# From chunk 2 on, both norms' rows are transposed by DMA instead of by TensorE in a hybrid decoder block

**Profile.** How to read it: one execution, slowest core, us unless ns; L and a number is a source line. 1 busy time by engine, 2 the same in 40 slices (tenths; PEclk the granted TensorE clock), 3 DMA queues, 4 the chain that set the end, 5 groups by cost and what they waited for, 6 DMA issues and landing times.

```text
span 2931.5 us, 50681 instructions; the slowest of 8 cores (2918.7 to 2931.5 us)
## 1 busy us (share of the span) xinstructions
PE 2771.7 (95%) x15366; PEld 1323.2 (45%) x15366; DVE 1808.1 (62%) x3886; ACT 1357.1 (46%) x2234; POOL 383.9 (13%) x746
## 2 busy tenths in 40 slices
PE   3469799999999999999999999999999999999997
PEld 1234344444444444444444444444444444444443
DVE  2656757667575666757566675756667475666653
ACT  4365343544545354454535445453544545354442
POOL 0021110202002020200202020020202002020101
PEclk9779999999999999999999999999999999999999
DMA  9989855544545554454545445455544545555354
GB/s 281 322 277 312 248 168 155 166 143 141 173 140 173 155 166 144 141 173 140 173 155 166 144 141 173 140 173 155 166 144 141 173 139 175 155 166 151 116 151 140
DMA packets 188168, 502.35 MB, mean 171 GB/s; under 512 B 21568, under 2 KB 21824, under 8 KB 187904
## 3 DMA queue, kind: packets, MB, share of 16 engines
q1 hardware_dynamic: 163584, 412.33, 47.0%
q0 software_dynamic: 24320, 86.78, 8.0%
HBM read 443.45 MB, written 55.57 MB: 170 GB/s over the span
## 4 chain that ended last, share of the span: by engine, by line
PE 88%; DMA 5%; issue 2%; ACT 2%; DVE 2%; SPq 0%; POOL 0%; DVEq 0%; ACTq 0%; POOLq 0%
PE ps L641 20%; PE ps L657 20%; PE ps L677 20%; PE ps L550 15%; PE ps L623 7%; DMA sb_fT<-ada_w_l 2%; PE ps L527 2%; PE ps L583 1%; PE ps L598 1%; PE ps L560 1%; DMA sb_wdn<-wdn_bf 1%; PE ps L536 1%; ACT sb_hTm L731 1%; PE ps L606 0%; DVE sb_a1b L1027 0%
## 5 line engine op out<-in xcount | busy, mean ns | idle before, releaser
L677 PE MATMUL ps<-sb_wdn,sb_fT 128*128 128x512 bf16 x2816 | 677.8, 381 | 2.1 <-DMA sb_wdn<-wdn_bf 1.8
L641 PE MATMUL ps<-sb_hTf,sb_wsu 128*128 128x512 bf16 x2816 | 665.3, 380 | 8.2 <-DVE sb_a1b L1027 5.0
L657 PE MATMUL ps<-sb_hTf,sb_wsu 128*128 128x512 bf16 x2816 | 663.5, 379 | 0.0
L1017 DVE SCALAR_TENSOR_TENSOR sb_a1b<-ps,sb_pack,sb_a1b 128x511 f32<-128x511 f32 x352 | 263.0, 747 | 408.0 <-ACT sb_a1b L795 407.9
L550 PE MATMUL ps<-sb_hTm,sb_wsi 128*128 128x512 bf16 x2176 | 503.2, 380 | 9.5 <-ACT sb_wsi L710 4.6
L657 PEld LDWEIGHTS ps<-sb_hTf,sb_wsu 128*128 128x128 bf16 x2816 | 275.7, 98 | 332.9 <-issue 2.6
L641 PEld LDWEIGHTS ps<-sb_hTf,sb_wsu 128*128 128x128 bf16 x2816 | 271.7, 98 | 323.9 <-issue 16.9
L677 PEld LDWEIGHTS ps<-sb_wdn,sb_fT 128*128 128x128 bf16 x2816 | 258.6, 98 | 301.8 <-issue 37.0
L795 ACT ACTIVATE sb_a1b<-ps,sb_pack 128x512 f32<-128x512 f32 x352 | 270.8, 769 | 176.3 <-PE ps L641 175.3
L550 PEld LDWEIGHTS ps<-sb_hTm,sb_wsi 128*128 128x128 bf16 x2176 | 212.9, 98 | 269.7 <-issue 16.4
L692 ACT ACTIVATE sb_junk<-sb_xin 128x1024 bf16<-128x1024 f32 x192 | 202.3, 1054 | 204.6 <-DVE sb_xin L1001 162.5
(11 more groups left out here) (125 smaller groups left out, 2676.4 us busy)
## 6 DMA issues: line engine op xcount, KB each, us to landing
sb_wsu<-wup_bf SPq DMA_DIRECT2D x660, 256.0 KB, 2.9
sb_wdn<-wdn_bf SPq DMA_DIRECT2D x150, 512.0 KB, 3.7
sb_wsi<-ws_bf SPq DMA_DIRECT2D x135, 512.0 KB, 3.5
out<-sb_xin POOLq DMA_DIRECT2D x64, 512.0 KB, 4.1
sb_xin<-x POOLq DMA_DIRECT2D x52, 512.0 KB, 8.1
sb_xin<-w_up_l SPq DMA_DIRECT2D x24, 512.0 KB, 10.4
wup_bf<-sb_wsu POOLq DMA_DIRECT2D x44, 256.0 KB, 7.8
sb_xin<-w_down_l SPq DMA_DIRECT2D x22, 512.0 KB, 6.9
```

What stands on the lines that cost most here:

```text
L641: ins = e.matmul(ps[t % 2][:, :], lhsT=wsu[n % NWU][:, 0, kc, :], rhs=hTf[:, kc, :], start=kc == 0, stop=kc == 7)
L657: ins = e.matmul(ps[2 + j % 2][:, :], lhsT=wsu[n % NWU][:, 1, kc, :], rhs=hTf[:, kc, :], start=kc == 0, stop=kc == 7)
L677: ins = e.matmul(ps[tt][:, :], lhsT=fT[:, j, tt * 128:(tt + 1) * 128], rhs=wdn[w % NWD][:, j - DB[b][0], :], start=j == 0, stop=j == NJ - 1)
L1017: e.scalar_tensor_tensor(out=a[:, 1:T], in0=gate[:, 0:T - 1], scalar=fw[:, j, 1:2], in1=a[:, 1:T], op0=ALU.mult, op1=ALU.add).then_inc(dv_ ...
```

**Old kernel.**

- time, median of 3 runs: 2927.8 us (2927.43 to 2928.68)
- profiled execution: 2933.06 us
- its span, slowest core: 2931.5 us (cores 2918.7 to 2931.5)
- TensorE busy: 2771.7 us, 95%
- VectorE busy: 1808.1 us, 62%
- ScalarE busy: 1357.1 us, 46%
- GpSimd busy: 383.9 us, 13%
- DMA moved: 502.35 MB, mean 171 GB/s
- granted TensorE clock: 0.982 on average

**Computes.**

```python
D_MODEL = 1024; BATCH = 8; SEQ = 8192; D_FF = 2816; D_IN = 2304; D_MIX = 1024

def rms_norm(x, g):
    y = x * lax.rsqrt(jnp.mean(x * x, axis=-1, keepdims=True) + EPS)
    return y * g

def reference(x, c, ...):
    mod = silu(c) @ ada_w + ada_b
    sh1, sc1, g1, sh2, sc2, g2 = jnp.split(mod, 6)
    h = rms_norm(x, norm1_g) * (1.0 + sc1) + sh1         # norm 1, scale and shift
    proj = h @ w_in + b_in
    q, k, v, gb, gc, xs = jnp.split(proj, ...)
    y_attn = sliding_window_attention(rope(q), rope(k), v, sinks)   # window 128
    y_conv = gc * causal_dwconv3(gb * xs, conv_w)
    y = concat([rms_norm(y_attn, ga), rms_norm(y_conv, gc_)])
    x = x + g1 * (y @ w_o)
    h = rms_norm(x, norm2_g) * (1.0 + sc2) + sh2         # norm 2, scale and shift
    gate, val = jnp.split(h @ w_up, 2)
    f = silu(causal_dwconv3(gate, ffn_conv_w, ffn_conv_b)) * val
    x = x + g2 * (f @ w_down)
    return rms_norm(x, final_norm_g)
```

**Patch.** For chunks 2 to 15 TensorE's transposes of both norms are left out. Instead SyncE issues, for each tile of 128 rows, a transposing DMA that writes `xn`'s rows as columns straight into `hTm` (norm 1) or `hTf` (norm 2), as soon as VectorE has scaled the tile and the input tile is free. ScalarE waits until all four tiles of the chunk have landed and then applies scale and shift in place, SBUF to SBUF. VectorE's next write of `xn` waits for the DMAs of norm 2 in place of TensorE's transposes. Chunks 0 and 1 stay as they were.

```diff
--- before.py
+++ after.py
@@ -29,6 +29,8 @@
 NB = len(DB)
 ATT = 17
 WO_FROM = 12
+T1_DMA = 2
+T2_DMA = 2
 A_KIND = ["q", "q", "q", "q", "k"] + ["xs", "gb", "gc"] * 4
 ROPE_AT = {4: 0, 7: 1, 10: 2, 13: 3, 16: 4}
 
@@ -303,6 +305,8 @@
 
         pe_ada = sem("pe_ada")
         pe_n1 = sem("pe_n1")
+        d_t1 = sem("d_t1")
+        d_t2 = sem("d_t2")
         pe_n2 = sem("pe_n2")
         pe_win = sem("pe_win")
         pe_ss = sem("pe_ss")
@@ -511,7 +515,7 @@
                                            rhs=w[:, kc, :], start=kc == 0, stop=kc == 7)
                     ins.then_inc(pe_ada, 1)
                 elif kind in ("t1", "t2"):
-                    if t == 4:
+                    if t == 4 or c >= {"t1": T1_DMA, "t2": T2_DMA}[kind]:
                         continue
                     p = t
                     if kind == "t1":
@@ -717,19 +721,19 @@
                         continue
                     p = t - 1
                     if kind == "t1":
-                        bank, hT, ac, sh, done = N1_BANK[p], hTm, a1c, modc[:, 0:8], ac_h1
-                        q.wait_ge(pe_n1, 4 * c + p + 1)
+                        bank, hT, ac, sh, done, by_dma = N1_BANK[p], hTm, a1c, modc[:, 0:8], ac_h1, c >= T1_DMA
+                        q.wait_ge(*((d_t1, 64 * (c - T1_DMA + 1)) if by_dma else (pe_n1, 4 * c + p + 1)))
                         q.wait_ge(dv_mod, 3)
                         q.wait_ge(pe_wo, 8 * c)
                     else:
-                        bank, hT, ac, sh, done = WO_BANK[p], hTf, a2c, modc[:, 16:24], ac_h2
-                        q.wait_ge(pe_n2, 4 * c + p + 1)
+                        bank, hT, ac, sh, done, by_dma = WO_BANK[p], hTf, a2c, modc[:, 16:24], ac_h2, c >= T2_DMA
+                        q.wait_ge(*((d_t2, 64 * (c - T2_DMA + 1)) if by_dma else (pe_n2, 4 * c + p + 1)))
                         q.wait_ge(dv_mod, 6)
                         q.wait_ge(pe_val, NJ * c)
                     for f in range(2):
                         fb = 2 * p + f
-                        e.activation(out=hT[:, fb, :], in_=psb[bank][:, f * 512:(f + 1) * 512], func=AF.Identity,
-                                     bias=sh[:, fb:fb + 1], scale=ac[:, fb:fb + 1]).then_inc(done, 1)
+                        e.activation(out=hT[:, fb, :], in_=hT[:, fb, :] if by_dma else psb[bank][:, f * 512:(f + 1) * 512],
+                                     func=AF.Identity, bias=sh[:, fb:fb + 1], scale=ac[:, fb:fb + 1]).then_inc(done, 1)
                 elif kind == "win":
                     a = t - 1
                     if 0 <= a < 17:
@@ -891,7 +895,7 @@
                     tt = t - 2
                     i = c % 2 * 4 + tt
                     q.wait_ge(gp_r["n1"], 4 * c + tt + 1)
-                    q.wait_ge(pe_n2, 4 * c)
+                    q.wait_ge(*((d_t2, 64 * (c - T2_DMA)) if c > T2_DMA else (pe_n2, 4 * c)))
                     e.tensor_scalar(out=xn[:, tt, :], in0=xin[:, xs(c, tt), :], scalar1=ry["n1"][:, i:i + 1],
                                     scalar2=None, op0=ALU.mult).then_inc(dv_xn, 1)
                 elif kind == "win":
@@ -1247,6 +1251,16 @@
                             load_tile(n)
                     elif t == len(PIECES) - 1:
                         e.dma_start(out=gfin_b[:], in_=gfin_d[0:1, :].partition_broadcast(128)).then_inc(d_gfin, 16)
+                if kind == "n1" and t >= 2 and c >= T1_DMA:
+                    tt = t - 2
+                    q.wait_ge(pe_wo, 8 * c)
+                    q.wait_ge(dv_xn, 8 * c + tt + 1)
+                    e.dma_start_transpose(out=hTm[:, :, tt * 128:(tt + 1) * 128], in_=xn[:, tt, :]).then_inc(d_t1, 16)
+                if kind == "wo" and t >= 4 and t % 2 == 0 and c >= T2_DMA:
+                    tt = t // 2 - 2
+                    q.wait_ge(pe_val, NJ * c)
+                    q.wait_ge(dv_xn, 8 * c + 4 + tt + 1)
+                    e.dma_start_transpose(out=hTf[:, :, tt * 128:(tt + 1) * 128], in_=xn[:, tt, :]).then_inc(d_t2, 16)
                 if kind == "win" and t < 17 and t % 2 == 0:
                     ahead("wi", load_wi, 9 * c + t // 2 + NWI)
                 elif kind == "up":
```

**Outcome.** Slower: a run takes 5.8% more time than it did.

The changed kernel is slower: it took 3084.78, 3087.1 (the profiled execution) and 3120.48 us, against a median of 2928.24 us for the kernel before; the ratio is 1.0575, interval 1.0504 to 1.0646. (One execution of 3462.64 us, in which one die ran at a lower granted clock, is not part of the ratio.)

A forecast was written before the change was run, and what follows sets the result against it. The prediction took TensorE, busy 95% of the span, to bound the kernel. It summed 2928 - 51 (transposes removed) + 15 (new idle time) = 2892 us, range 2868 to 2950.

The forecast's parts named there:

- 896 transposes of 57 ns are 51 us off the path.: TensorE, chunks 2 to 15: dropping 64 transposes per chunk, 57 ns each, shortens the chain of waits by 51 us.
- nothing new holds TensorE up: Condition on TensorE, busy 95% of the span: only then does removed work shorten the run almost one for one.
- A transpose of 256 KB lands 4 to 6 us after its issue.: SyncE's 112 added DMAs: landing estimated at 4 to 6 us, against 2.9 us for a plain load of that size.
- At norm 1 ScalarE starts 3.5 us late, the second PSUM buffer absorbs it, 1 us of TensorE idle per chunk.: Norm 1: applying starts about 2647, not 2643.5; the stall of about 3 us, partly absorbed, leaves TensorE 1 us idle.
- At norm 2 the last tile lands at 4 to 6 us, 1 to 2 us idle.: Norm 2: tile scaled at 2787.2 lands at 2791 to 2793, applying ends 2797 to 2799; TensorE idles 1 to 2 us.
- The sum of the new idle time, 15 us.: TensorE, both norms: some 2.5 us idle per chunk, 35 us at worst, 15 more likely because in-order work has slack.
- The opposing case: Both norms: a transpose occupies queue or SyncE some 8 us, applying 4 us late, 2989 us; chance of slower 0.22.
- ScalarE's apply step: ScalarE at both norms: applying should get a little cheaper from SBUF than from PSUM, off the path; no size given.

**Why the prediction was wrong.**

**The cause.** The change costs 152 us of span, because the rows now land later than ScalarE and TensorE want them, at both norms, and because at norm 2 the last transposing DMA and the down weights run into four 512 KB loads of x: in chunks 2 to 13 it took 9.7 to 14.6 us to land. TensorE gained 51 us of work not done, and lost about 142 us in new idle time and about 59 us in slower matmuls, at half the granted clock after the gaps (on a core whose matmuls all have a record). The forecast had put 15 us for the idle time and nothing for slower matmuls. With the loads of x held back until the transposes had landed, the whole change cost 2.2% in place of 5.75%. With norm 2 alone moved to DMA the kernel took 4.0% longer, with norm 1 alone 1.6%.

**"896 transposes of 57 ns are 51 us off the path."** Right in size. With norm 1 alone moved and given room, TensorE's busy time fell from 2771.7 to 2746.4 us, 25.3 us for half of them. That this comes off the end one for one was said on the condition that nothing new holds TensorE up, and that condition failed.

**"A transpose of 256 KB lands 4 to 6 us after its issue."** No row priced it; the estimate came from a plain load of 2.9 us. The median was right or even high: 3.5 us at norm 1 and 4.3 us at norm 2 on the slowest core (4.3 and 5.0 on another). The tail was missed, up to 6.9 and 14.6 us, and the apply steps wait for the last of four tiles, so the tail counts; at norm 2 it is the last tile of each chunk that makes the tail. The Trainium skill, DMA: Bandwidth & Descriptors, Latency and other measured facts, gives DMA transposes an effective 261 GB/s with a non-contiguous middle dimension and 350 to 400 when contiguous. Here the hardware DMA queue's packets took 192 us more of all 16 engines than before (50.9% of 3083.9 us less 47.0% of 2931.5 us) for 112 transposes, 1.7 us each or about 150 GB/s, waiting on other traffic included. With norm 1 alone moved and given room it was 63 us for 56 of them (49.3% of 2921.8 us less the same), 1.1 us each or about 235 GB/s: near the lower of the two rates where little else is in the way.

**"At norm 1 ScalarE starts 3.5 us late, the second PSUM buffer absorbs it, 1 us of TensorE idle per chunk."** This step failed in its size. The start of the apply steps was forecast well: 5.3 us after the last row's scaling in the median, against 1.5 us before, so 3.8 us late. But ScalarE waited 68.2 / 14 = 4.9 us per chunk for the landing, and then four apply steps, 2.9 us, still stood ahead of the gate eviction, after which VectorE reads the gate product's PSUM buffer for the last time and TensorE may write it again. TensorE's wait behind it was 52.1 us against 5.0 before, 3.4 us per chunk in place of 1. In one chunk the eviction began 7.3 us after its product had ended (2622.70 against 2615.41 on the timeline) and TensorE stood still for 5.2 us: the second buffer took up only some 2 us. With the same DMAs and more room between the last row and the apply steps, in which ScalarE evicted gate products, the 1.6% loss turned into 0.9987 of the time before (interval 0.9974 to 1.0).

**"At norm 2 the last tile lands at 4 to 6 us, 1 to 2 us idle."** This is the largest error. The loads of x, which GpSimd issues at this very point, in the kernel before too, were left out of the estimate. In chunks 2 to 13 they began 0.8 to 1.3 us ahead of the last transpose, which then took 9.7 to 14.6 us to land, and the down weights issued behind it, which are needed within microseconds, were late as well (up to 13.9 us, against 9.1 before). The wait for down weights, 64.8 us in all, is not in the prediction at all. Holding the x loads until the transposes had landed brought the whole change from 1.0575 to 1.022 of the time before; the slowest landing fell from 14.6 to 6.7 us and the wait for down weights to 6.4 us. In the chunk where the loads happened to come 1.2 us behind the last transpose, it landed after 4.8 us.

**The sum of the new idle time, 15 us.** The two norms' terms add up to 2 to 3 us per chunk, 28 to 42 us; the prediction called 35 the worst and took 15, "as in-order work has slack elsewhere". No row showed such slack, and 142 us were measured.

**No term for the clock.** The forecast priced idle time alone. In a gap of 7.7 us the granted clock fell from 1.00 to 0.50 and was back only about nine microseconds after TensorE had work again. Over the run the slower matmuls came to about 59 us, four tenths of the new idle time again. Two runs with the same work for TensorE show the same: with norm 1 alone moved its matmuls took 2768.5 us, and with room before the apply steps, so with 33.5 us less idle (208.9 against 175.4), they took 2746.4 us.

**The opposing case was named with the wrong mechanism.** It was that a transpose occupies SyncE or the queue for 8 us, so that applying starts 4 us late at both norms (2989 us). The 4 us were about right at norm 1 and far too few at norm 2, where in the chunk shown it was 12 us (14.6 us after the last row against 2.2 before); the reason given was not the one found. A transposing DMA occupied SyncE for 1.2 us, and SyncE's in-order waits for the rows, put alone into the kernel before, gave 0.9995 of its time (0.9984 to 1.0006). What was late was the landing.

**What stays open.** With x held, more room and norm 2 alone by DMA, the kernel was still 1.0% slower, with 23.0 us of waits for down weights. Whether the transposes' packets or the tighter schedule cause these was not tried. Nor was the kernel before run with the changed orders of rounds, so how much of either result the order alone makes is not known.

**What to carry to other kernels.**

Work taken off the busiest engine and given to DMA is paid for by the landing of the last piece, not by the median one: list every other transfer issued in the same stretch, large prefetches above all, and see which is issued first. A median over all pieces hides it: here 4.3 us, with 9.7 to 14.6 us for the last piece in twelve chunks of fourteen. Where an in-order engine consumes the result, count also what stands in its queue behind that wait. The Trainium skill, DMA: Bandwidth & Descriptors, Rules for kernel authors, advises to issue a DMA early and to wait on it late; the run with more room before the apply steps agrees, 1.6% slower without that room and no slower with it. And a gap on TensorE can cost more than its length: here 142 us of idle came with about 59 us of slower matmuls.

**What the runs showed of the hardware.**

- A DMA transpose of 128 x 1024 bf16, SBUF to SBUF, landed 3.0 us after its issue at best, 3.5 and 4.3 us in the median at the two norms, and 9.7 to 14.6 us where the first of four 512 KB loads was issued some 1 us ahead of it and the others within 1.1 us behind. It occupied SyncE for 1.2 us, against 0.3 us of a plain load.
- Each one moved in about 1056 packets ((281856 - 163584) / 112) of about 250 bytes, where the packets of the same queue in the kernel before had 2.5 KB on average (412.33 MB in 163584).
- Two loads of down weights issued right behind such a late transpose took 13.6 us (256 KB) and 12.2 us (512 KB); one issued just ahead of it took 4.2 us (512 KB).
- ScalarE's apply step was no faster from SBUF in place than from PSUM: 0.80 us against 0.78 us, where the prediction had it cheaper.
